# A fused transformer block on Trainium2: the order of the first loads, of a Sin and of a reciprocal at the start of the kernel

### What is the reference?

```python
def first_block(x, c, ada_w, ada_b, norm_g, ffn_w_in, ffn_w_out, pool_w, ...):
    c_silu = jax.nn.silu(c)
    ...
        mods = jnp.split(c_silu @ ada_w[layer] + ada_b[layer], N_MOD, axis=-1)
        sh, sc, g = mods[0], mods[1], mods[2]
        h = modulate(rms_norm(x, norm_g[layer, 0]), sh, sc)
        x = x + MACARON_WEIGHT * (1.0 + g)[:, None, :] * swiglu(h, ffn_w_in[layer, 0], ffn_w_out[layer, 0])
...
def reference(x, c, ...):
    x = first_block(...)          # two layers: feed-forward, pooling or attention, feed-forward
    return second_block(x, ...)   # state-space branch and latent attention, gated and merged
```

### Which lines change?

On the queue of SyncE, the load of unit 0 moves behind the fourth block of modulation weights, and the rest of the constants (cons) moves ahead of all four first units. On ScalarE, the Sin of the reduced angle moves from behind the first normalisation to ahead of the squares of x, and the split of unit 2 moves ahead of the normalisation's high parts. On VectorE, the reciprocal of the denominator moves from the first feed-forward stage to behind modulation block 2; block 3 comes ahead of the root instead of behind the split of unit 0; the coefficients come ahead of the split of unit 0; and the split of unit 1 moves behind the eight low parts (norm_t is the eight norm_tile, then the eight norm_lo).

```diff
--- before.py
+++ after.py
@@ -402,11 +402,10 @@
             g_load_block(1)
             sp.dma_start(x[:], xin).then_inc(x_in, 16)
             g_load_block(2)
-            load_unit(sp, 0, 0)
             g_load_block(3)
-            for k in range(1, LAND):
+            sp.dma_start(cons[:, n_first:], cons_d[:, n_first:]).then_inc(con_in, 16)
+            for k in range(LAND):
                 load_unit(sp, k, k)
-            sp.dma_start(cons[:, n_first:], cons_d[:, n_first:]).then_inc(con_in, 16)
             sp.dma_start(pos_i[64:96].bitcast(I32), pos_d).then_inc(pos_in, 16)
             sp.dma_start(band, band_d).then_inc(band_in, 16)
             for f in range(4):
@@ -1121,14 +1120,13 @@
             link(nc.scalar.activation(ssm_s[:, 0], vec("logdt", 0, 32), ACT.Exp))
             act.wait_ge(ang_done, 1)
             link(nc.scalar.activation(ssm_s[:, 1], ssm_s[:, 2], ACT.Exp))
+            act.wait_ge(ang_done, 2)
+            nc.scalar.activation(ssm_s[:, 5:7], ssm_s[:, 3:5], ACT.Sin).then_inc(sin_done, 1)
             act.wait_ge(one_in, 16)
             squares(0, lambda k: act.wait_ge(x_in, 16))
-            split_hi(act, 0)
-            split_hi(act, 1)
+            for k in range(3):
+                split_hi(act, k)
             norm_hi(0)
-            split_hi(act, 2)
-            act.wait_ge(ang_done, 2)
-            nc.scalar.activation(ssm_s[:, 5:7], ssm_s[:, 3:5], ACT.Sin).then_inc(sin_done, 1)
             ffn(0, 3)
             split("pool", 0, 2)
             split_hi(act, UNIT["ffn1"])
@@ -1472,9 +1470,6 @@
                 if G_FIRST[f]:
                     g_block(b)
                     b += 1
-                if f == 0:
-                    dve.wait_ge(den_done, 1)
-                    V.reciprocal(ssm_s[:, 12], ssm_s[:, 12]).then_inc(den_done, 1)
                 j0 = 2
                 for part, (reps, vector) in enumerate(SEGMENTS[f]):
                     if f == 3 and part == 1:
@@ -1513,17 +1508,16 @@
 
             dve.wait_ge(csilu_done, 1)
             dve.wait_ge(vec_in, 16)
-            for b in range(G_PRE - 1):
+            for b in range(G_PRE):
                 g_block(b)
+                if b == 2:
+                    dve.wait_ge(den_done, 1)
+                    V.reciprocal(ssm_s[:, 12], ssm_s[:, 12]).then_inc(den_done, 1)
             root(0)
+            norm_coef(0)
             split_lo(dve, 0)
-            g_block(G_PRE - 1)
-            norm_coef(0)
-            for k in range(KT):
-                norm_tile(0, k, t_buf)
+            norm_t(0)
             split_lo(dve, 1)
-            for k in range(KT):
-                norm_lo(0, k, t_buf, x_hi, x_lo)
             split_lo(dve, 2)
 
             def rng(name, a, b):
```

### What did one profiled run look like?

The page is one execution under the profiler, slowest core; times in us unless marked ns, Lnnn a source line. Parts: engine busy times, 40 slices in busy tenths (PEclk is TensorE's granted clock), DMA queues, the critical chain, the costliest instruction groups (busy, mean ns, idle before and its releaser), DMA issues.

```text
span 1392.0 us, 26989 instructions
## 1 busy us (share of the span) xinstructions
PE 1286.2 (92%) x10608; PEld 1246.5 (90%) x10608; DVE 1091.7 (78%) x1694; ACT 623.9 (45%) x948; POOL 193.4 (14%) x209
## 2 busy tenths in 40 slices
PE   1899997899999897999989879999999898999996
PEld 1899997899999877999988879999999687999996
DVE  6988988798877887888876657899977786886574
ACT  3533344434343634333355453443365455355452
POOL 4699700000000010000001000000001101431000
PEclk9999999899999998999999899999999999999999
DMA  9998987288887356988853238997665389556551
GB/s 370 338 340 302 310 303 272 95 327 303 303 303 242 122 184 220 343 301 311 297 172 122 67 122 303 350 329 252 219 191 169 57 180 159 151 147 197 163 185 56
DMA packets 110743, 319.35 MB, mean 229 GB/s; under 512 B 24080, under 2 KB 35632, under 8 KB 110384
## 3 DMA queue, kind: packets, MB, share of 16 engines
q1 hardware_dynamic: 110640, 317.92, 69.0%
HBM read 312.86 MB, written 5.01 MB: 228 GB/s over the span
## 4 chain that ended last, share of the span: by engine, by line
PE 80%; DVE 9%; ACT 5%; issue 3%; DMA 3%; SPq 0%; DVEq 0%; ACTq 0%
PE tiles L370 17%; PE tiles L372 17%; PE tiles L371 17%; PE acc L370 6%; PE acc L371 6%; PE acc L372 6%; ACT w_hi L358 2%; PE nrm L536 2%; DMA land<-in_stream 2%; DVE w_lo L362 1%; PE tiles L559 1%; PE acc L673 1%; DVE arena L1401 1%; DMA x<-in_x_t 1%; PE tiles L561 1%
## 5 line engine op out<-in xcount | busy, mean ns | idle before, releaser
L358 ACT CAST w_hi<-land 128x1024 fp32r<-128x1024 f32 x391 | 408.5, 1046 | 475.1 <-PE tiles L372 295.6
L362 DVE TENSOR_TENSOR w_lo<-land,w_hi 128x1024 fp32r<-128x1024 f32 x391 | 484.1, 1245 | 174.8 <-ACT w_hi L358 173.6
L370 PE MATMUL tiles<-x_hi,w_hi 128*128 128x256 f32 x1464 | 419.3, 286 | 8.6 <-ACT arena L1096 3.9
L371 PE MATMUL tiles<-x_lo,w_hi 128*128 128x256 f32 x1464 | 415.0, 283 | 0.0
L372 PE MATMUL tiles<-x_hi,w_lo 128*128 128x256 f32 x1464 | 414.9, 283 | 0.0
L370 PEld LDWEIGHTS tiles<-x_hi,w_hi 128*128 128x128 f32 x1464 | 281.5, 192 | 12.5 <-ACT arena L1096 4.1
L371 PEld LDWEIGHTS tiles<-x_lo,w_hi 128*128 128x128 f32 x1464 | 281.5, 192 | 1.1 <-issue 1.0
L372 PEld LDWEIGHTS tiles<-x_hi,w_lo 128*128 128x128 f32 x1464 | 281.4, 192 | 0.0
L1356 DVE SCALAR_TENSOR_TENSOR arena<-arena 128x1024 f32<-128x1024 f32 x184 | 226.4, 1237 | 12.2 <-ACT arena L1119 8.9
L370 PE MATMUL acc<-h_hi,w_hi 128*128 128x256 f32 x704 | 199.3, 283 | 0.0
L371 PE MATMUL acc<-h_lo,w_hi 128*128 128x256 f32 x704 | 199.2, 283 | 0.0
(11 more groups left out here) (329 smaller groups left out, 1565.7 us busy)
## 6 DMA issues: line engine op xcount, KB each, us to landing
land<-in_stream SPq DMA_DIRECT2D x391, 512.0 KB, 4.4
arena<-in_gstream SPq DMA_DIRECT2D x184, 512.0 KB, 6.4
w_dram<-arena SPq DMA_DIRECT2D x3, 512.0 KB, 6.1
arena<-w_dram SPq DMA_DIRECT2D x6, 256.0 KB, 9.1
arena<-in_c_rows SPq DMA_DIRECT2D x2, 512.0 KB, 4.8
x<-in_x_t SPq DMA_DIRECT2D x1, 1024.0 KB, 13.6
arena<-in_ssm_bn SPq DMA_DIRECT2D x1, 1024.0 KB, 5.6
u_dram<-arena SPq DMA_DIRECT2D x1, 1024.0 KB, 5.3
```

The lines of the kernel that those rows point to most:

```text
L358: nc.scalar.copy(w_hi[:, u % RING], land[:, u % LAND]).then_inc(hi_done, 1)
L362: nc.vector.tensor_tensor(w_lo[:, u % RING], land[:, u % LAND], w_hi[:, u % RING].bitcast(F32), ALU.subtract).then_inc(lo_done, 1)
L370: nc.tensor.matmul(outs, lh, rh, start=first, stop=False, **kw)
L371: nc.tensor.matmul(outs, lh, rl, start=False, stop=False, **kw)
```

### How long did it take before?

| what | value |
| --- | --- |
| time, median of 3 | 1394.78 us (1393.8 to 1396.79) |
| the profiled execution's own time; its span | 1393.8 us; 1392.0 us |
| TensorE matmul busy | 1286.2 us (92%) |
| VectorE, ScalarE, GpSimd busy | 1091.7, 623.9, 193.4 us |
| chain that ended last: TensorE, VectorE, ScalarE, DMA | 80%, 9%, 5%, 3% |
| one modulation reduction on VectorE (L1356), mean | 1237 ns |
| one split_lo on VectorE (L362), mean | 1245 ns |
| one split_hi on ScalarE (L358), mean | 1046 ns |
| the Sin's activation (L1131) | 0.26 us |

### What happened to the run time?

The edit cost 0.87% of the run time.

The changed kernel took 1407.73 us (median of 4 runs, 1405.48 to 1408.48) against 1394.29 us before: a ratio of 1.0087, with a 95% interval of 1.0067 to 1.0107. All 13 recorded executions of the changed kernel lie between 1402.27 and 1409.56 us. The two profiled executions have spans of 1402.9 and 1392.0 us, 10.9 us apart.

What follows compares the result with a forecast made beforehand. TensorE is nearly full from 55.4 us, so the start of this steady part was taken to set the end. The terms 7 + 3 + 1 - 1 gave +10 us, 1404.8 us, range 1400.0 to 1408.5.

Steps and rivals of the forecast that it cites:

- Squares 11.7 us late, 4.7 us of it filled by modulation block 3, first projection matmul 7 us late: Kernel head: Sin first starts ScalarE's squares near 32.1 instead of 20.43 us; first projection matmul near 44.7 instead of 37.65.
- The reciprocal's wait on VectorE hides behind the late root: Head, VectorE: the moved reciprocal makes it wait for GpSimd to about 34 us, which should still hide; no loss added.
- The split of unit 1 behind the eight low parts makes the second unit's pass wait some 3 us, and the clock perhaps 1 more: Head, TensorE: second unit waits some 3 us after the first unit's pass of 3.4 us, perhaps 1 more on low clock.
- One microsecond comes back, since units land well ahead and the reciprocal leaves the loop's entry: Before the split that ends at 55.4 us: earlier landings and the moved reciprocal return about 1 us.
- Unit 4's long landing might set the start instead, and the loss vanish: Start of the steady part: if unit 4's 13.95 us landing sets it, time is about 1394; chance of same 0.04.
- The sum of 10 us, 1404.8 us: Whole kernel: 7 + 3 + 1 - 1 = +10 us, giving 1404.8 us; chance of slower 0.93.
- the first term: Head: the first projection matmul comes about 7 us later, the 7 in the sum.

### Why the kernel became slower, and where the prediction was right and wrong

The main cause is the Sin ahead of the squares of x. ScalarE runs its instructions in order, and the Sin needs an angle that GpSimd finishes only at 28.90 us, whereas the squares, which stand behind it, had everything they need by about 20.4 us, where they started before the change. Of the 10.9 us that the traces differ by, 6.5 are the late first projection matmul that follows from it. With the Sin alone moved in the kernel before, the squares started at 31.61 us, the pass over weight unit 5 (from there on TensorE runs nearly without gaps) began 10.2 us late, and the ratio to the kernel before was 1.0070 (1.0044 to 1.0096).

The second cause is the split of weight unit 1. A split is the VectorE instruction that makes a unit's low part, and TensorE's pass over the unit needs it; the change put it behind the eight low parts of x. That is the other 4.4 us. With the Sin, the reciprocal and this split put back and only the load order, the early split of unit 2 on ScalarE and the places of block 3 and the coefficients left, the ratio was 0.9990 (0.9972 to 1.0008): nothing else of the change costs anything that these runs can measure.

- *Squares 11.7 us late, 4.7 us of it filled by modulation block 3, first projection matmul 7 us late.* Right: 11.5 us and 6.5 us (37.65 to 44.17). Without block 3 (four modulation reductions on VectorE) in the gap, as when the Sin alone is moved in the kernel before, it came at 47.98, 10.3 us late.
- *The reciprocal's wait on VectorE hides behind the late root.* Right: the reciprocal ran at 33.29, block 3 ended at 38.3, the root was wanted at 39.42. But it is a second late path, only 3.0 us shorter: with the Sin put behind the squares and their root and the reciprocal left, the first projection matmul still came at 41.18, and the ratio was 1.0078 (1.0056 to 1.0100), not clear of 1.0087. With the reciprocal alone put back (a single execution, 1409.01 us) it came at 46.49, later than with both moved. Sin and reciprocal have to be put back together; then the matmul came at 38.06 and the ratio fell to 1.0019 (1.0005 to 1.0032).
- *The split of unit 1 behind the eight low parts makes the second unit's pass wait some 3 us, and the clock perhaps 1 more.* Right: the idle time was 2.91 us, and the pass over unit 1 took 2.98 instead of 1.91 us, as the granted clock fell to half within it. With this split alone put back in front of the low parts, the pass took 1.91 us again, unit 5 began at 62.07 instead of 66.32, and the ratio fell from 1.0087 to 1.0047 (1.0032 to 1.0063). This loss stands beside the Sin's: with the Sin and the reciprocal put back instead, unit 5 still began 2.8 us late.
- *One microsecond comes back, since units land well ahead and the reciprocal leaves the loop's entry.* Wrong, and this is the term that was mis-sized: from the end of the low parts' products to unit 5 the kernel took 10.11 us before and 10.07 after, so nothing came back. The two gains were there. Before the change, the split of unit 4 on ScalarE waited for its load and began just as the products ended (45.27); after it, the split waited 7.8 us for TensorE to be done with unit 0, whose slot it takes, and no longer for a load, and began 0.7 us ahead of the end of the products (55.55 and 56.25). The reciprocal's 0.26 us on VectorE were gone as well. This is the row of ScalarE in the kernel before:

```profile
45.27 1.05 ACT L358 CAST w_hi<-land 128x1024 fp32r<-128x1024 f32 x1 [1.52 <-DMA land<-in_stream]
```

  What the prediction put at nothing is that GpSimd, once it has the reciprocal early, works beside VectorE in this stretch and slows it. These are the four reductions of modulation block 4 on VectorE's timeline of the changed kernel:

```profile
59.71 1.44 DVE L1354 SCALAR_TENSOR_TENSOR arena<-arena 128x1024 f32<-128x1024 f32 x1
...
61.08 1.43 DVE L1354 SCALAR_TENSOR_TENSOR arena<-arena 128x1024 f32<-128x1024 f32 x1
...
62.44 1.47 DVE L1354 SCALAR_TENSOR_TENSOR arena<-arena 128x1024 f32<-128x1024 f32 x1
...
63.84 1.25 DVE L1354 SCALAR_TENSOR_TENSOR arena<-arena 128x1024 f32<-128x1024 f32 x1
```

  They took 5.3 us in all (59.71 to 65.02), where before the change they took 4.7 (49.23 to 53.91), and the step just ahead of them, the low part of the hidden tile, took 0.64 instead of 0.42 us. With the reciprocal alone put back (a single execution), GpSimd stood waiting for it, the four reductions took 4.6 us, and the stretch took 9.25 us; with the Sin alone moved in the kernel before, 4.6 and 9.27. So a microsecond was to be had, and moving the reciprocal lost it again.
- *Unit 4's long landing might set the start instead, and the loss vanish.* It did not. In the changed kernel ScalarE waited at unit 4 for TensorE and not for the load. In the kernel before the load did hold up the start, but by less than a microsecond (10.11 us from the end of the products to unit 5, against 9.27 with the Sin alone moved, where unit 4 was in early), so it could not hide a loss of 10.
- *The sum of 10 us, 1404.8 us.* The two traces differ by 10.9 us, all of it before unit 5; from there on both took 1336.6 us, so nothing later absorbed it, as forecast. That the sum is so near is in part luck: the first term came 0.5 us smaller than forecast, which offsets half of the microsecond that did not come back. The timed medians differ by 13.4 us, and the interval of the ratio (9.3 to 14.9 us) holds both. Between single executions of these kernels the stretch from unit 5 to the end varied from 1334.7 to 1339.7 us; whether the change adds something there cannot be told from one trace of each, and is left open.

### What carries over to other kernels?

An instruction placed early on an in-order engine holds everything behind it until its own input is there: ask when its producer ends, not when its engine is free. If two engines can each be held by the same late producer, undoing one of the two moves gives back only a part or nothing: here 3.0 of 6.5 us at the first projection matmul with the Sin put back, and with the reciprocal put back 2.3 us more were lost. When an operation must stand in the gap between two uses of TensorE, look at what TensorE needs next: here one 1.2 us split, put behind eight low parts, cost 3 us of idle time and some 1 us at the low clock. And when a wait is moved out of a busy stretch, ask which engine it kept still there: here the reciprocal saved VectorE 0.3 us and let GpSimd slow it by more.

### What did the runs show of the hardware?

GpSimd's small steps depend on what VectorE does beside them. On GpSimd's timeline of the changed kernel, a step on 32 columns took 1.11 us while VectorE ran reductions with two inputs in SBUF (33.56 to 38.22 us), and 0.24 us while VectorE ran a reciprocal with one input (39.42 to 41.17):

```profile
34.90 1.11 POOL L1951 TENSOR_TENSOR ssm_s<-ssm_s,vecs 128x32 f32<-128x32 f32 x1
...
37.28 1.11 POOL L1953 TENSOR_TENSOR ssm_s<-ssm_s 128x32 f32<-128x32 f32 x1
...
40.11 0.24 POOL L1905 TENSOR_TENSOR arena<-ssm_s 128x32 f32<-128x32 f32 x1
```

The Trainium skill, page "SBUF — State Buffer", section "Who interferes with whom", says that a VectorE instruction with two SBUF inputs contends with a GpSimd instruction that reads SBUF, and that one with a single SBUF input outside the two-port modes does not. This case's traces agree: 1.11 against 0.24 us. It runs the other way too: the reductions of block 4 took up to 1.47 us beside GpSimd's work, and 1.22 us with the Sin alone moved in the kernel before, where GpSimd stood still at that time. So a wait on VectorE made GpSimd quicker: with the reciprocal's wait taken away from VectorE and the Sin left early, the angle was done at 32.45 instead of 28.90 us, and the first projection matmul came 2.3 us later still, at 46.49.

The Sin and the Sqrt behind it each took a table load of 1.28 us on ScalarE. The Trainium skill, page "ScalarE: Activation LUTs", section "What ACT_TABLE_LOAD costs", gives about 1283 ns for the load itself; the traces agree. The same section adds a drain of about 1380 ns to every switch of tables, and here the rows differ: in the changed kernel the Sin's activation began at 30.27 us, 0.01 us behind the end of its load, and the load for Sqrt at 30.55, 0.02 us behind the end of the Sin. A table load need not wait for the data: with the Sin put behind the squares and their root it started at 27.20, ahead of the angle's end at 28.51; with the Sin ahead of the squares it started at 28.98, just behind that end (28.90). What decides between the two is left open.
